# First layer's key roots: narrow sums, one reciprocal, and a spread by TensorE

## The edit

The squares of the two key heads, summed before with a full matrix of ones (so that every partition got the sum), are summed into four column groups of 32 partitions, 128 columns for each head. One square root and one reciprocal cover both heads on 256 columns. Four matmuls for each head then spread the inverse roots over all partitions and tokens, into the bank that the rope of that head's turn has left: head 0 behind block 8, head 1 behind block 9 (the v block). The multiplications of the keys move on DVE: head 0 from iteration 7 to 9, head 1 from iteration 8 to behind the last rope, ahead of the last four taps.

```diff
-        krt = view("krt", [2, T], r_big + 24576)
+        krt = view("krt", [2 * P], r_big + 24576)
 ...
-                    for h in range(A_KV):
-                        A(krt[:, h, :], (p5, p7)[h][:, :], ACT.Sqrt, scale=1.0 / A_HD, bias=epsc[:, 0:1])\
-                            .then_inc(s("krt_ready"), 1)
+                    A(krt[:, :], p5[:, 0:2 * P], ACT.Sqrt, scale=1.0 / A_HD, bias=epsc[:, 0:1]).then_inc(s("krt_ready"), 1)
 ...
             def scale_key(h):
-                dve.wait_ge(s("krt_ready"), h + 1)
-                step(V_.reciprocal(krt[:, h, :], krt[:, h, :]))
-                V_.tensor_tensor(QK[:, h, :], QK[:, h, :], krt[:, h, :], ALU.mult).then_inc(s("k_scaled"), 1)
+                dve.wait_ge(s("k_spread"), h + 1)
+                V_.tensor_tensor(QK[:, h, :], QK[:, h, :], ROT_BANK[h][:, :], ALU.mult).then_inc(s("k_scaled"), 1)
 ...
                 if n >= 6:
                     rope_tile(n - 6)
-                if n in (7, 8):
-                    scale_key(n - 7)
+                if n == 7:
+                    dve.wait_ge(s("krt_ready"), 1)
+                    V_.reciprocal(krt[:, :], krt[:, :]).then_inc(s("kinv_ready"), 1)
+                if n == 9:
+                    scale_key(0)
                 conv_taps(TAPS[n][1])
             dve.wait_ge(s("aux_done"), 5)
             V_.tensor_copy(qrow[:, :], p7[:, 0:P]).then_inc(s("qrow_ready"), 1)
             rope_tile(4)
+            scale_key(1)
             conv_taps(4)
             dve.wait_ge(block_done, len(blocksA))
             V_.tensor_copy(V[:, :, :].rearrange("p (b t) n -> p b (t n)", b=2), acc[:, 2:4, :]).then_inc(read_dve, 1)
 ...
+            def spread_key(h):
+                pe.wait_ge(s("kinv_ready"), 1)
+                pe.wait_ge(s("rope_done"), 3 + h)
+                for g in range(TT):
+                    ins = mm(ROT_BANK[h][:, g * P:(g + 1) * P], cst("spread", g * P, (g + 1) * P), krt[:, h * P:(h + 1) * P],
+                             start=True, stop=True)
+                ins.then_inc(s("k_spread"), 1)
 ...
                 if m == 0:
-                    mm(p5[:, :], cst("ones"), sqA[:, 0, 0, :], start=True, stop=True)
-                    mm(p7[:, :], cst("ones"), sqA[:, 0, 1, :], start=True, stop=True)
+                    for h in range(A_KV):
+                        for g in range(TT):
+                            mm(p5[32 * g:32 * g + 32, h * P:(h + 1) * P], cst("ones", 0, 32),
+                               sqA[:, 0, h, g * P:(g + 1) * P], start=True, stop=True)
 ...
+                if m == 4:
+                    pe.wait_ge(s("k_scaled"), 1)
 ...
                 if 6 <= n <= 8:
                     auxA(n - 5)
+                if n >= 8:
+                    spread_key(n - 8)
 
             def query_roots():
                 pe.wait_ge(s("qrow_ready"), 1)
+                pe.wait_ge(s("k_scaled"), 2)
 ...
-            pe.wait_ge(s("k_scaled"), 2)
+            pe.wait_ge(s("k_scaled"), 1)
```

More of the change, by code:

```diff
@@ L1528, in _ @@
                     rope(Kc[:, 0:LAT], p6[:, 0:LAT], modc[:, 0:LAT], cst("cosC"), cst("sinC"))
-                    dve.wait_ge(s("krt_ready"), 3)
+                    dve.wait_ge(s("krt_ready"), 2)
                     step(V_.reciprocal(kroot, kroot))
@@ L1839, in auxA @@
                 if m == 0:
-                    mm(p5[:, :], cst("ones"), sqA[:, 0, 0, :], start=True, stop=True)
-                    mm(p7[:, :], cst("ones"), sqA[:, 0, 1, :], start=True, stop=True)
+                    for h in range(A_KV):
+                        for g in range(TT):
+                            mm(p5[32 * g:32 * g + 32, h * P:(h + 1) * P], cst("ones", 0, 32),
+                               sqA[:, 0, h, g * P:(g + 1) * P], start=True, stop=True)
                 else:
                     if m == 1:
-                        pe.wait_ge(s("krt_ready"), 2)
+                        pe.wait_ge(s("krt_ready"), 1)
                     for i in range(2):
@@ L2210, in _ @@
                 if n == 12:
-                    pe.wait_ge(s("krt_ready"), 3)
+                    pe.wait_ge(s("krt_ready"), 2)
                     pe.wait_ge(s("ex_ready"), 1)
```

## What the kernel has to compute

```python
# even_mixer, layer 0 (A_HEADS = 8, A_KV_HEADS = 2, head size 128)
q, k, v, glu = jnp.split(h @ w_in, cuts, axis=-1)
q = apply_rope(rms_norm(heads(q, A_HEAD_DIM), q_g), cos, sin)
k = apply_rope(rms_norm(heads(k, A_HEAD_DIM), k_g), cos, sin)
kc = rms_norm(heads(kc, A_HEAD_DIM), k_g)
attn = dense_block_attention(q, jnp.concatenate([kc, k], axis=1), jnp.concatenate([vc, v], axis=1))
conv = conv_module(glu, dw_w, dw_b, cn_g, cn_b)      # depthwise, 31 taps
# rms_norm: x / sqrt(mean(x * x) + EPS) * g, so each key is divided by a root
```

## The kernel as it stood

| what | value |
|---|---|
| median of 3 runs | 1226.78 us |
| profiled execution's own time | 1224.43 us |
| span of the profile | 1222.6 us |
| PE busy | 1163.7 us, 95% |
| DVE busy | 715.9 us, 59% |
| ACT busy | 483.2 us, 40% |
| chain that ended last | PE 77%, DVE 17%, DMA 2%, ACT 2% |
| granted TensorE clock, mean | 0.991 |

### Its profile

One profiled execution on the slowest core, in us unless ns is written; L12 is line 12 of the kernel. 1 busy time (PEld: TensorE's weight loads), 2 busy tenths in 40 slices (PEclk: granted clock), 3 DMA queues, 4 the chain that ended last, 5 costly groups with the idle time before them and its releaser, 6 DMA issues.

```text
span 1222.6 us, 18071 instructions
## 1 busy us (share of the span) xinstructions
PE 1163.7 (95%) x7366; PEld 943.9 (77%) x7366; DVE 715.9 (59%) x1167; ACT 483.2 (40%) x720; POOL 30.2 (2%) x31
## 2 busy tenths in 40 slices
PE   4799999999999999999999999999889999999998
PEld 2477775677678888888887668898455798999998
DVE  2779997843543333423333378977979645556544
ACT  3413325652443332222222333464148735554432
POOL 0200000000000000000000000001500000000000
PEclk9799999999999999999999999999999999999999
DMA  8745436016553223333124553434214157646632
GB/s 323 285 138 175 161 138 215 2 61 214 174 172 103 86 58 98 126 115 103 57 67 151 191 192 109 131 115 147 84 37 139 36 173 254 194 132 215 203 111 96
DMA packets 123308, 170.70 MB, mean 140 GB/s; under 512 B 4797, under 2 KB 112743, under 8 KB 117991
## 3 DMA queue, kind: packets, MB, share of 16 engines
q1 hardware_dynamic: 120406, 164.99, 40.6%
q10 hardware_dynamic: 2833, 4.74, 1.2%
HBM read 168.63 MB, written 1.08 MB: 139 GB/s over the span
## 4 chain that ended last, share of the span: by engine, by line
PE 77%; DVE 17%; DMA 2%; ACT 2%; issue 2%; SPq 0%; POOL 0%; ACTq 0%; DVEq 0%
PE acc L1795 21%; PE acc L1796 20%; PE acc L1797 20%; DVE Y L1174 5%; PE pmod L1740 2%; DVE w_lo L544 2%; PE acc L1812 1%; PE acc L1814 1%; PE acc L1813 1%; PE p L1701 1%; PE acc L1701 1%; PE p L2347 1%; DVE seg L1605 1%; PE acc L2321 1%; DMA raw<-in_mod_w 1%
## 5 line engine op out<-in xcount | busy, mean ns | idle before, releaser
L544 DVE TENSOR_TENSOR w_lo<-raw,w_hi 128x1024 fp32r<-128x1024 f32 x234 | 259.6, 1151 | 242.0 <-ACT w_hi L535 241.7
L535 ACT ACTIVATE w_hi<-raw 128x1024 fp32r<-128x1024 f32 (+1 forms) x236 | 221.6, 987 | 438.4 <-PE acc L1797 408.0
L1795 PE MATMUL acc<-Hhi,w_hi 128*128 128x512 f32 (+1 forms) x992 | 339.7, 342 | 8.1 <-POOL Hlo L615 5.8
L1797 PE MATMUL acc<-Hhi,w_lo 128*128 128x512 f32 (+1 forms) x992 | 337.3, 340 | 0.0
L1796 PE MATMUL acc<-Hlo,w_hi 128*128 128x512 f32 (+1 forms) x992 | 337.2, 340 | 0.0
L1795 PEld LDWEIGHTS acc<-Hhi,w_hi 128*128 128x128 f32 x992 | 188.5, 190 | 33.6 <-issue 10.0
L1797 PEld LDWEIGHTS acc<-Hhi,w_lo 128*128 128x128 f32 x992 | 188.4, 190 | 20.9
L1796 PEld LDWEIGHTS acc<-Hlo,w_hi 128*128 128x128 f32 x992 | 188.6, 190 | 20.5
L1795 PE MATMUL acc<-hid_hi,w_hi 128*128 128x512 f32 (+1 forms) x448 | 157.1, 351 | 0.0
L1796 PE MATMUL acc<-hid_lo,w_hi 128*128 128x512 f32 (+1 forms) x448 | 155.7, 348 | 0.0
L1797 PE MATMUL acc<-hid_hi,w_lo 128*128 128x512 f32 (+1 forms) x448 | 155.7, 348 | 0.0
(11 more groups left out here) (298 smaller groups left out, 1333.7 us busy)
## 6 DMA issues: line engine op xcount, KB each, us to landing
raw<-in_mod_w SPq DMA_DIRECT2D x48, 1024.0 KB, 5.1
raw<-in_ffn_w_in SPq DMA_DIRECT2D x44, 1024.0 KB, 5.1
raw<-in_od_w_in SPq DMA_DIRECT2D x15, 1024.0 KB, 5.3
raw<-in_ffn_w_out SPq DMA_DIRECT2D x16, 768.0 KB, 4.5
raw<-in_ev_w_in SPq DMA_DIRECT2D x10, 1024.0 KB, 7.6
raw<-in_ffn_w_out SPq DMA_DIRECT2D x16, 640.0 KB, 4.3
raw<-in_od_w_out SPq DMA_DIRECT2D x8, 1024.0 KB, 5.1
raw<-in_ev_w_out SPq DMA_DIRECT2D x8, 768.0 KB, 5.9
```

The costliest lines, as they stand in the source:

```text
L535: nc.scalar.activation(w_hi[:, w % 2, c0:c1], raw[:, r % RAW_SLOTS, c0:c1], ACT.Copy)\
L544: nc.vector.tensor_tensor(w_lo[:, w % 2, c0:c1], raw[:, r % RAW_SLOTS, c0:c1], w_hi[:, w % 2, c0:c1].bitcast(F32), ALU.subtract).then_inc( ...
L1795: mm(outs[m], hi[:, j, cols], xh, start=(first and j == 0), stop=False)
L1797: ins = mm(outs[m], lo[:, j, cols], xh, start=False, stop=(last and j == kts - 1))
```

## A guess before measuring

PE bounds the kernel to the v block's end, then waits for DVE's copy of V. From 174.0 us the terms reach 179.8 less 0.1, against 176.5: about 3.1 us later, carried on slightly reduced, 1229.7 us (1227.8 to 1231.2).

## Measured

New time over old: 1.0029, so close to no change.

The kernel after takes 1229.28 us (median of 10 runs, 1228.48 to 1230.06) against 1226.42 us of the kernel before in the same ten rounds: ratio 1.0029, 95% interval 1.0021 to 1.0037. It is slower, by 2.6 to 4.5 us. The ratio itself stands for 3.6 us and the two medians differ by 2.86: the kernel before has four of its ten runs at 1224.3 to 1225.0 us and six at 1226.1 to 1227.8, so its median alone says less than the interval.

A forecast was written before the change was run, and what follows sets the result against it.

The forecast's parts named there:

- PE sets the pace up to the end of the v block: Up to the v block's end PE is busy without a gap; DVE's some 5 us less work is lost in waiting.
- PE's own balance: Up to the v block's end: narrow sums save about 1 us, head 0's spread takes it back; end about 174.0 us.
- The sum from there to V: From the v block's end at 174.0 us: spread 1.2, multiplication 0.7, four taps 2.7, copy of V 1.2, less overlap 0.1.
- Attention swallows a little: Behind the copy of V: waits of attention may swallow part of the about 3.1 us delay; a little taken off.
- The two ways to a better time that it named: Attention's waits swallow the late start, or DVE's freed 5 us end the v block sooner; kernel takes 1226.5 us.

## Afterwards

### Why the prediction was right, and what it left out

The prediction was 1229.7 us (1227.8 to 1231.2), slower; measured were 1229.28 us, ratio 1.0029 (1.0021 to 1.0037). Its main mechanism, a late copy of V that delays attention, is shown; one cost was missing, and one assumption on attention was wrong.

**The main cause.** The inverse roots of key head 1 are spread by PE behind the whole v block, and DVE, which works in program order, had four convolution taps and the copy of V behind the multiplication that needs them. V is copied 3.0 us later, and the scores of unit 1 (the second piece of attention, which waits for that copy) and all of attention with it. With the four taps put ahead of that multiplication, and nothing else of the change touched, the kernel took 1224.60 us against 1225.62 us of the kernel before, ratio 0.9994 (0.9985 to 1.0003); with the spread moved into the v block, 1226.28 us against the same 1225.62, ratio 0.9999 (0.9989 to 1.0009).

**PE sets the pace up to the end of the v block, so DVE's saved work buys nothing there: right.** The reciprocals fell from 6.70 to 1.75 us, and DVE then waited 2.6, 1.4 and 3.9 us for others. With half of the old reciprocals' work left out of the kernel before, V came 0.93 us sooner in the trace and attention's first low half 0.75 us sooner, not 3.2, and the ratio was 1.0000 (0.9991 to 1.0009), which can't tell 0.75 us from nothing. The chain of waits of the kernel before ran through DVE in this stretch, which tempts one to credit it with all of DVE's time; PE was busy for 34.00 of the 34 us from 140 to 174 us too.

**PE's own balance: right.** The narrow sums save 1.27 us (1.82 to 0.55 us; the forecast of about 1 named no row for it) and each spread holds PE 0.89 us (forecast 0.9). PE ended the v block 0.3 us sooner, counted from the key sums.

**The sum from there to V: right.** DVE stood idle from 171.6 us (forecast about 172.5). Spread to multiplication 1.16 us (forecast 1.2), multiplication 0.69, four taps 2.73, copy 1.22 us. The copy of V came 3.00 us later; forecast were 3.1, where the written terms add up to 3.2 (179.8 less 0.1, less 176.5).

**What it left out: the clock.** The sum took the time behind V as unchanged. But PE stood still for 3.53 us, from 176.66 us; near 178.8 us the granted clock fell from 1.00 to 0.50 (2.4 to 1.2 GHz) and stayed there to about 185.6 us, with PE at work again from 180.19 us. Two score matmul records took 2.05 us in place of 1.10. From the copy of V to attention's first low half it took 21.38 us in place of 19.97. With three matmuls whose result nothing uses put into PE's wait, V just as late, the clock did not fall there and the stretch took 19.98 us. That is 1.4 us of the trace which the prediction did not have. The timed runs don't show it by themselves: with the three matmuls the ratio was 1.0024 (1.0014 to 1.0035), with six, which outlasted the wait, 1.0016 (1.0007 to 1.0025). In the three-matmul trace the gain was lost again at about 806 us, where the clock was at half for some microseconds as it was not before or after the change. All ten timed runs of the kernel after had a mean granted clock of 0.987 or 0.988, and 51 of 52 runs of the kernel before, made beside the experiments, 0.990 to 0.993; a fall to half for 6.8 us of 1227 is 0.003, which fits such a fall in all ten but does not show it. By the Trainium skill, "TensorE: Matmul & The Clock Gate", section "What's actually happening", the half rate is the idle engine's default state and activity releases it; the trace agrees, with 0.50 behind the idle stretch and 1.00 again after PE had been at work. It isn't all that brings the clock down: the fall at about 806 us came with no gap of PE over 0.4 us.

**Attention swallows a little: wrong.** The prediction took something off the 3.1 us for waits in attention that might absorb it. None was absorbed: the first low half came 3.00 + 1.41 = 4.41 us later, and the trace was still 4.42 us behind at a reciprocal near 796 us and 4.41 us at a copy near 830 us, in the second layer. The timed loss is 2.6 to 4.5 us by its interval and 3.6 us by its ratio. That the forecast of 2.9 us sat so near the difference of the medians, 2.86 us, is luck: a term of 1.4 us was missing, something was taken off for an effect that did not come, and the median of the kernel before could move by 2 us between its two groups of runs. The trace's 4.4 us lies inside the interval, at its upper end, and the single pair of traces can't be held against it: behind attention's last low half the same program differs by up to 2.7 us between the profiled executions of these kernels (925.2 to 927.9 us to the last low half of the second layer's feed-forward). Part of such a difference is a further stretch of the clock at half between 802 and 810 us, which two of the seven traces show and which took 1.3 us in each.

**The two ways to a better time that it named: neither came.** Attention did not hide the late start, and a faster DVE did not end the v block sooner.

**Open.** With the spread inside the v block the runs fell into two groups, 1222.4 to 1223.8 us and 1226.2 to 1227.9 us. What the second group met wasn't traced. The traced execution, of the first group, was only 0.13 us ahead of the kernel before near 796 us, so it stays open whether the change, well placed, gains anything that times can show.

### What to carry to other kernels

When a result is handed from one in-order engine to another and back, look at what stands behind the wait in the receiver's program: here 2.7 us of work that needed nothing of the result stood behind it, and exchanging two calls took the whole loss away. Work saved on an engine is worth at most the wait that it ends on the engine that sets the pace, which was 1.38 us here and not the 4.95 us saved. A wait of PE that grows, here from 1.38 to 3.53 us, should be priced twice, once as the wait and once for the slower clock behind it. And where a gain of about 1 us doesn't show in the times, compare the traces at marks along the program: here 0.75 and 1.4 us were visible for 600 us and then hidden by a fall of the clock elsewhere.

### What the runs showed of the hardware

- With the change the granted clock fell during an idle stretch of 3.53 us, about 2.1 us after PE's last matmul had ended, and was whole again some 5.4 us after PE had taken up work. Idle stretches of 1.38, 0.88, 0.86, 0.45 and 0.44 us at the same place left it at 1.00.
- The clock also fell where PE had no long gap. With the reciprocals of the kernel before halved it was at 0.50 from about 802.7 us, at the end of twenty matmuls of 16 columns back to back, and PE's longest gap there was 0.39 us; the kernel before ran the same instructions with the same gap at 1.00. The fall cost 1.26 us (from 0.75 us ahead to 0.51 us behind). With three matmuls in PE's wait the same happened at 806 us and cost 1.29 us. Why these two executions and not the other five is open.
- A full fp32 matmul of 128x512 took 0.89 us of PE (six in 5.32 us). It leaves two records in the profile, which are one instruction of the program here (12 records for six matmuls), so reading one record as one matmul gives half its time.
- The reciprocal's time follows its columns: 3.35 us for 512, 1.75 us for 256 and 0.95 us for 128, against 0.69 us for a multiplication of 512.
